# Gather and combine of a mixture of experts as fp32 products instead of pairs of rounded ones, the table of extra passes written from another queue and earlier, and two down weights loaded ahead

## The chip, the core and the metric

The kernel runs on one core of a Trainium2 chip. The metric is device time in microseconds (us) of one execution, from the first to the last instruction and the little that lies around them. It was 1443.56 us before, the median of three runs (1441.83 to 1446.32). The profile comes from one more execution.

## The reference

Two layers work on 256 tokens of width 1024 (`DEPTH = 2`, fp32 throughout). Each is a mixer (attention and a recurrent memory) and then a mixture of experts; each half ends in a layer norm. The change touches only the experts:

```python
def moe_ffn(x, router_w, router_b, w_gate, w_up, w_down, s_gate, s_up, s_down):
    scores = jax.nn.sigmoid((x @ router_w).astype(jnp.float32))
    ...                      # group-limited choice of 8 of 64 experts per token; gate = normalised score * 2.5
    def body(y, blk):
        tok, wt, e = blk
        xb = x[tok]
        hb = jax.nn.silu(xb @ w_gate[e]) * (xb @ w_up[e])
        return y.at[tok].add((hb @ w_down[e]) * wt[:, None]), None
    ...
    shared = (jax.nn.silu(x @ s_gate) * (x @ s_up)) @ s_down
    return y + shared
x = layer_norm(DN_ALPHA * x + ff, ln2_g[layer], ln2_b[layer])
```

Each of the 64 experts has three weight matrices of 1 MB (1024 x 256 twice, 256 x 1024 once), so one layer reads 64 x 3 MB of routed weights.

## The kernel before

All of the experts of one layer are done in `output_and_experts` (line 272). An expert gets 64 places (slots) for tokens. Two experts make a pair, so that their 2 x 64 slots fill 128 rows; there are 32 pairs in a layer. Four pairs share one gather and make a group, called a quad in the code: 8 quads a layer. Quad 0 is written out, quads 1 to 6 are a loop, quad 7 is written out again.

**Gather** (`pe_gather`, lines 366 to 379). A matrix `match` of zeros and ones says which token sits in which slot. For each of the 8 parts `kk` of the width and each of the 2 blocks `t` of tokens, TensorE multiplies x by `match` with 512 columns (8 experts x 64 slots). Before this, x is split once a layer into `x_high`, rounded to the type fp32r by ScalarE (`high_part`, line 667), and the rest `x_low = x - x_high`, by VectorE (`low_part`, line 783). Each product is made twice, once with each part: 8 x 2 x 2 = 32 instructions a quad. ScalarE and VectorE by turns copy the results out of PSUM (lines 691 and 836), and from the third part on TensorE waits for the copy of two parts earlier.

**A pair** (`pair` on TensorE): the up product (`pe_up`, line 363, 16 instructions with 64 columns of weights each, one expert in either half of the array), then the combine of the pair before for token block 0 (`pe_combine`, line 418), the turn of the hidden values (line 403), the combine for block 1, and the down product (`pe_down`, line 426, 8 instructions). `pe_combine` multiplies the turned `match` by the output of the pair before, 512 columns at a time, and adds up in PSUM. That output is also split, into `high` (ScalarE, lines 710 and 712) and `low` (VectorE, lines 905 and 907): 2 blocks x 2 halves x 2 parts = 8 instructions a pair. In pair 3 of a quad the gather of the next quad comes ahead of the combine.

**The weights** come over SP's queue into a ring of two pairs (`w_up`, `w_down`: places 0 and 1 for even pairs, 2 and 3 for odd ones). `refill_up(p)` waits until the up product of pair p-2 is done, `refill_down(p)` until its down product is done, in the order of a loop, lines 462 to 465.

**The table of extra passes.** An expert with more than 64 tokens needs extra passes. VectorE works their table out early in the layer (`table_i`, line 880). After the last refill SP writes it to DRAM (line 468), waits, reads it back to all partitions (line 470), and waits again. TensorE waits for that (`table_back`) and loads the number of extra passes into a register, ahead of the last pair of the layer. In the traced execution there were no extra passes.

Places in SBUF: `x_low` lies over the buffer of the layer norm (`RESID_OFFSET`), `x_high` has its own 8 KB a partition. `fetch_next` on SP (line 485) loads the first weights of layer 1 after the experts of layer 0.

Of the kernel before, what the change touches and what calls it, by code (L numbers as in the profile page):

```python
# [21 lines left out]
P = 128  # L22
D = 1024
# [220 lines left out]
def expert_semaphores(ctx, nc, layer):  # L244

    return semaphores(ctx, nc, f"experts{layer}", "router gu0 gu1 dn0 dn1")
# [10 lines left out]
def load_down(sp, k, d, layer, slot, e, sem):  # L257
    sp.dma_start(k.w_down[slot][:], d.moe_w_down[layer, bass.ds(e, 1)].rearrange("e (j p) n -> p (e j) n", p=P)).then_inc(sem, 16)


def load_early_experts(sp, k, d, layer, x, places_0_1_free):

    sp.dma_start(k.router_w[:], d.router_w[layer].rearrange("(p k) e -> p k e", k=KD)).then_inc(x.router, 16)
    sp.dma_start(k.router_b[:], d.router_b[layer:layer + 1].to_broadcast([P, N_EXP])).then_inc(x.router, 16)
    for e in range(2):
        places_0_1_free(e)
        load_up(sp, k, d, layer, e, e, x.gu0)
    for e in range(2):
        load_down(sp, k, d, layer, e, e, x.dn0)


def output_and_experts(nc, k, d, layer, x, chunks, out=None, fetch_next=None):
# [12 lines left out]
    names = ("mixed variance1 root1 normed1 tables shared_w shared_wd xT_psum xT dve x_high parts logits scores selected places "  # L285
# [3 lines left out]
             "gates matchT match_turned high_a high_b low_a low_b "  # L289
             "down_a down_b combined "  # L290
             "v_back v_load v_shifted v_match v_silu v_h v_up v_gather v_xsel_a v_xsel_b v_turned v_turned_sb v_down v_high v_low v_gates_read "
# [18 lines left out]
    high = at("out_high", [P, D], F32R, SHARED_OFFSET)  # L310
    low = at("out_low", [P, D], F32R, SHARED_OFFSET + 4 * D)
    matchT = at("matchT", [P, 4, S], F32R, SHARED_OFFSET + 8 * D)
    hT = at("hT", [P, KF * P], F32, SHARED_OFFSET + 12 * D)
# [31 lines left out]
    back = at("back", [P, MAX_OVER, 4], F32, SHARED_OFFSET + 13 * D)  # L345
    shifted = at("shifted", [P, NT, 2], F32, SHARED_OFFSET + 14 * D)
# [20 lines left out]
    def pe_gather(taken, matched):  # L367

        for kk in range(KD):
            if kk >= 2:  # L370
                nc.tensor.wait_ge((s.xsel_a, s.xsel_b)[kk % 2], taken + kk // 2)
            for t in range(NT):
                if kk == 0 and t == 1:
                    nc.tensor.wait_ge(s.match, matched)
                for part in (x_high, x_low):
                    last = nc.tensor.matmul(k.psum[:, 4 + kk % 2, :], part[:, t, kk, :],  # L376
                                            match[:, t, :, :].rearrange("p e s -> p (e s)"),
                                            start=t == 0 and part is x_high, stop=t == NT - 1 and part is x_low)
            last.then_inc((s.gather_a, s.gather_b)[kk % 2], 1)

    def pe_gather_two(bank):

        for c in range(4):
            for t in range(NT):
                for part in (x_high, x_low):
                    last = nc.tensor.matmul(k.psum[:, bank, c * P:(c + 1) * P], part[:, t, 4 * (bank - 4) + c, :],
                                            match[:, t, 0:2, :].rearrange("p e s -> p (e s)"),
                                            start=t == 0 and part is x_high, stop=t == NT - 1 and part is x_low)
# [34 lines left out]
    def pe_down(slots, half, bank):  # L423
        for j in range(KF):
            for e in range(2):
                last = nc.tensor.matmul(k.psum[e * SLOTS:(e + 1) * SLOTS, bank, :], hT[:, j * P + e * SLOTS:j * P + (e + 1) * SLOTS],  # L426
                                        k.w_down[slots[e]][:, j, half * BANK:(half + 1) * BANK],
# [8 lines left out]
    with nc.Block(no_gpsimd_drain=True) as block:  # L436
        @block.sync
        def _(sp):
            sp.dma_start(shared_w[:, 0], d.shared_w_gate[layer].rearrange("(p k) f -> p k f", k=KD)).then_inc(s.shared_w, 16)
            sp.dma_start(shared_w[:, 1], d.shared_w_up[layer].rearrange("(p k) f -> p k f", k=KD)).then_inc(s.shared_w, 16)  # L440
            for e in range(2, 4):
                load_down(sp, k, d, layer, e, e, dn[1])
# [14 lines left out]
            def refill_down(p, i, par):  # L457
                sp.wait_ge(s.down_b, p - 1)
                for j in range(2):
                    load_down(sp, k, d, layer, 2 * par + j, 4 * i + 2 * par + j, dn[par])  # L460

            with sp.Fori(1, PAIRS // 2) as i:
# [7 lines left out]
            sp.dma_start(back_i[:].rearrange("p b c -> p (b c)"),  # L470
                         k.over_dram.rearrange("b c -> (b c)").unsqueeze(0).to_broadcast([P, MAX_OVER * 4])
                         ).then_inc(s.table_back, 16)
            sp.wait_ge(s.table_back, 16)
            n_over = sp.value_load(k.over_dram[0:1, 2:3], min_val=0, max_val=MAX_OVER)
            with sp.If(n_over > 0):
                sp.wait_ge(s.combined, PAIRS)
                with sp.Fori(0, (n_over + 1) // 2) as i:
# [3 lines left out]
                    for j, e in enumerate(experts):  # L481
                        load_up(sp, k, d, layer, 2 + j, e, s.v_load)
                        load_down(sp, k, d, layer, 2 + j, e, s.v_load)
# [9 lines left out]
        def _(pe):  # L493
# [44 lines left out]
            pe.wait_ge(s.parts, NT)  # L538
# [11 lines left out]
            def pair(q, i, first=False, final=False):  # L550
# [13 lines left out]
                else:  # L564
                    pe.wait_ge(s.low_a, p)
                    pe.wait_ge(s.low_b, p)
# [29 lines left out]
                pe.wait_ge(dn[par], 32 * (turn + 1))  # L596
# [4 lines left out]
                pe_down(slots, 0, 4).then_inc(s.down_a, 1)  # L601
                pe_down(slots, 1, 7).then_inc(s.down_b, 1)
# [12 lines left out]
            pe.wait_ge(s.low_a, PAIRS)  # L615
            pe.wait_ge(s.low_b, PAIRS)
# [7 lines left out]
            with pe.If(n_over > 0):  # L624
# [4 lines left out]
                with pe.Fori(0, (n_over + 1) // 2) as i:  # L629
# [12 lines left out]
                    pe_down((2, 3), 0, 4)  # L642
                    pe_down((2, 3), 1, 7).then_inc(s.v_down, 1)
                    pe.wait_ge(s.v_low, 2 * i + 2)
# [5 lines left out]
        def _(act):  # L650
# [14 lines left out]
            def high_part(t):  # L665
                act.wait_ge(s.normed1, t + 1)
                nc.scalar.copy(x_high[:, t], k.x[:, t, :].rearrange("p (c k) -> p k c", k=KD)).then_inc(s.x_high, 1)

# [8 lines left out]
            high_part(0)  # L677
            take_xT(1)
            scores(0)
            high_part(1)  # L680
# [14 lines left out]
            def pair(q, i, first=False, final=False):  # L695
# [18 lines left out]
            for i in range(4):  # L714
# [9 lines left out]
            with act.If(n_over > 0):  # L724
                with act.Fori(0, (n_over + 1) // 2) as i:
# [8 lines left out]
                    nc.scalar.copy(high[:, 0:BANK], k.psum[:, 4, :]).then_inc(s.v_high, 1)  # L734
                    nc.scalar.copy(high[:, BANK:], turn_ps).then_inc(s.v_high, 1)
# [27 lines left out]
        def _(dve):  # L763
# [16 lines left out]
            def low_part(t):  # L780
                dve.wait_ge(s.x_high, t + 1)
                dve.wait_ge(s.normed1, t + 1)
                nc.vector.tensor_tensor(x_low[:, t], k.x[:, t, :].rearrange("p (c k) -> p k c", k=KD), x_high[:, t],
                                        ALU.subtract).then_inc(s.parts, 1)

# [13 lines left out]
            low_part(0)  # L799
            group_heads(0)  # L800
            low_part(1)
# [80 lines left out]
            def pair(q, i, first=False, final=False):  # L882
# [1435 lines left out]
```

## Time and profile before

| what | value |
|---|---|
| median of the runs | 1443.56 us |
| the profiled execution, its own time | 1440.45 us |
| its span, first to last instruction | 1438.7 us |
| mean granted TensorE clock | 0.968 |
| TensorE busy | 1345.1 us, 93% |
| VectorE, ScalarE busy | 424.6 us, 317.4 us |
| data moved by DMA | 446.24 MB, mean 310 GB/s |

The experts of the two layers take most of the span: from the first gather at 242 us to about 745 us, and from 922 us to the end. A row of the chain of waits gives the start, the length and the engine with the line; `x16` behind it counts the records in it. An fp32 product leaves two records in this trace, an fp32r product one: line 515 has 8 products in the first pair of a layer, and 16 records.

### The profile page before, as it was taken

To read this page: it belongs to the slowest core of one execution; us is meant where nothing else is said; L and a number is where in the kernel's file an instruction comes from. 1 tells how busy PE (TensorE), PEld (TensorE's weight loads), DVE (VectorE), ACT (ScalarE), POOL (GpSimd) and SP (SyncE) were. 2 spreads that over 40 slices of the span, in tenths; PEclk is the share of its full clock that TensorE was granted. 3 is DMA by queue.
4 is the path that set the end of the run, shared out by engine and by line. 5 is a ranking of instruction groups with operands and counts; after the bars stand their busy time and mean duration, and the time that the engine had idled before them with its cause. 6 is when DMAs were issued, how large, how long until landed. Compare 5 with 4: busy or idle time off the path is not lost. (4 is left out here: it accounts for less than half of the span.)

```text
span 1438.7 us, 16559 instructions
## 1 busy us (share of the span) xinstructions
PE 1345.1 (93%) x6265; PEld 672.7 (47%) x6265; DVE 424.6 (30%) x897; ACT 317.4 (22%) x670; POOL 18.2 (1%) x92
## 2 busy tenths in 40 slices
PE   7897889999999999999959879999999999999985
PEld 5665855343444434444325545544344343443432
DVE  2465527222221222212134234712212122121213
ACT  2354223111111111111112231311112111121111
POOL 1001000000000000000000000000000000000000
PEclk9998999999999999999989999999999999999997
DMA  9215025799999999999944522488999999999990
GB/s 348 91 36 206 1 77 215 283 376 397 418 417 417 419 416 419 417 418 418 415 169 154 191 109 97 195 337 364 408 417 418 418 417 419 418 417 419 416 383 32
DMA packets 93651, 446.24 MB, mean 310 GB/s; under 512 B 9972, under 2 KB 12455, under 8 KB 60327
## 3 DMA queue, kind: packets, MB, share of 16 engines
q1 hardware_dynamic: 93606, 445.64, 76.9%
q8 instruction: 29, 0.48, 0.1%
q14 instruction: 16, 0.12, 0.0%
HBM read 444.57 MB, written 1.05 MB: 310 GB/s over the span
## 5 line engine op out<-in xcount | busy, mean ns | idle before, releaser
L363 PE MATMUL psum<-w_up_ring,moe_x_selected 128*64 128x512 f32 x2048 | 455.0, 597 | 16.4 <-issue 16.4
L363 PEld LDWEIGHTS psum<-w_up_ring,moe_x_selected 128*64 128x64 f32 x2048 | 148.5, 138 | 311.0 <-issue 311.0
L426 PE MATMUL psum<-w_down_ring,moe_hT 128*64 128x512 f32 x1024 | 233.9, 598 | 0.9 <-ACT moe_hT L705 0.9
L887 DVE SCALAR_TENSOR_TENSOR moe_h<-moe_silu,moe_slot_gate,psum 128x256 f32<-128x256 f32 x64 | 30.7, 480 | 398.6 <-ACT moe_silu L698 398.6
L426 PEld LDWEIGHTS psum<-w_down_ring,moe_hT 128*64 128x64 f32 x1024 | 67.9, 136 | 134.4 <-issue 133.0
L698 ACT ACTIVATE moe_silu<-psum 128x256 f32<-128x256 f32 x64 | 24.6, 384 | 426.4 <-PE psum L363 426.4
L418 PE MATMUL psum<-moe_out_high,moe_matchT 128*128 128x512 f32 x256 | 113.9, 445 | 0.0
L905 DVE TENSOR_TENSOR moe_out_low<-psum,moe_out_high 128x512 fp32r<-128x512 f32 x64 | 44.3, 692 | 232.7 <-ACT moe_out_high L710 232.7
L376 PE MATMUL psum<-moe_match,moe_x_high 128*128 128x512 f32 x256 | 108.6, 424 | 0.0
L418 PE MATMUL psum<-moe_out_low,moe_matchT 128*128 128x512 f32 x256 | 101.3, 396 | 0.0
L376 PE MATMUL psum<-moe_match,moe_x_low 128*128 128x512 f32 x256 | 101.0, 395 | 0.0
L710 ACT CAST moe_out_high<-psum 128x512 fp32r<-128x512 f32 x64 | 37.5, 585 | 146.2 <-PE psum L426 146.2
L418 PEld LDWEIGHTS psum<-moe_out_high,moe_matchT 128*128 128x128 f32 x256 | 48.1, 188 | 44.9 <-issue 38.9
L836 DVE COPY moe_x_selected<-psum 128x512 f32<-128x512 f32 x64 | 44.3, 692 | 76.4 <-PE psum L376 76.4
L376 PEld LDWEIGHTS psum<-moe_match,moe_x_high 128*128 128x128 f32 x256 | 48.0, 187 | 37.1 <-DVE moe_x_selected L836 14.1
L907 DVE TENSOR_TENSOR moe_out_low<-psum,moe_out_high 128x512 fp32r<-128x512 f32 x64 | 44.3, 692 | 65.6 <-ACT moe_out_high L712 65.6
L1861 PE MATMUL psum<-w_up_ring,mixed_transposed 128*128 128x512 f32 x128 | 58.7, 614 | 4.5 <-PEq L72 4.5
L691 ACT COPY moe_x_selected<-psum 128x512 f32<-128x512 f32 x64 | 37.5, 587 | 91.6 <-PE psum L376 91.6
L712 ACT CAST moe_out_high<-psum 128x512 fp32r<-128x512 f32 x64 | 37.5, 585 | 72.4 <-PE psum L426 72.4
L376 PEld LDWEIGHTS psum<-moe_match,moe_x_low 128*128 128x128 f32 x256 | 48.2, 188 | 8.0 <-issue 0.5
L418 PEld LDWEIGHTS psum<-moe_out_low,moe_matchT 128*128 128x128 f32 x256 | 48.4, 189 | 6.4 <-issue 0.5
L1000 PE MATMUL psum<-x_transposed,w_up_ring 128*128 128x256 f32 x192 | 43.8, 391 | 4.5 <-PEq L72 3.7
(490 smaller groups left out, 1115.7 us busy)
## 6 DMA issues: line engine op xcount, KB each, us to landing
w_up_ring<-in_moe_w_gate SPq DMA_DIRECT2D x128, 1024.0 KB, 11.2
w_up_ring<-in_moe_w_up SPq DMA_DIRECT2D x128, 1024.0 KB, 13.3
w_down_ring<-in_moe_w_down SPq DMA_DIRECT2D x128, 1024.0 KB, 12.6
w_up_ring<-in_ev_w_in SPq DMA_DIRECT2D x4, 2048.0 KB, 12.2
w_up_ring<-in_od_w_in SPq DMA_DIRECT2D x4, 2048.0 KB, 10.4
w_up_ring<-in_ev_w_out SPq DMA_DIRECT2D x2, 2048.0 KB, 9.6
w_up_ring<-in_od_w_out SPq DMA_DIRECT2D x2, 2048.0 KB, 7.6
ln_gain_bias<-in_ln_g SPq DMA_DIRECT2D x4, 512.0 KB, 9.0
```

Source lines behind the costliest of these rows:

```text
L363: last = nc.tensor.matmul(k.psum[e * SLOTS:(e + 1) * SLOTS, 6, :], xsel[:, kk, own:own + SLOTS], up_view(slots[e], kk), start=kk == 0, sto ...
L376: last = nc.tensor.matmul(k.psum[:, 4 + kk % 2, :], part[:, t, kk, :], match[:, t, :, :].rearrange("p e s -> p (e s)"), start=t == 0 and p ...
L418: last = nc.tensor.matmul(k.psum[:, 2 * t + half, :], matchT[:, i, t * P:(t + 1) * P], o[:, half * BANK:(half + 1) * BANK], start=begin an ...
L426: last = nc.tensor.matmul(k.psum[e * SLOTS:(e + 1) * SLOTS, bank, :], hT[:, j * P + e * SLOTS:j * P + (e + 1) * SLOTS], k.w_down[slots[e]] ...
L691: nc.scalar.copy(xsel[:, 2 * c, :], k.psum[:, 4, :]).then_inc(s.xsel_a, 1)
L710: nc.scalar.copy(high[:, 0:BANK], k.psum[:, 4, :]).then_inc(s.high_a, 1)
L712: nc.scalar.copy(high[:, BANK:], turn_ps).then_inc(s.high_b, 1)
L836: nc.vector.tensor_copy(xsel[:, 2 * c + 1, :], k.psum[:, 5, :]).then_inc(s.xsel_b, 1)
L905: nc.vector.tensor_tensor(low[:, 0:BANK], k.psum[:, 4, :], high[:, 0:BANK], ALU.subtract).then_inc(s.low_a, 1)
L907: nc.vector.tensor_tensor(low[:, BANK:], turn_ps, high[:, BANK:], ALU.subtract).then_inc(s.low_b, 1)
L1000: last = nc.tensor.matmul(place, w[:, kk, (c % GH) * P:(c % GH + 1) * P], k.xT[:, kk, :], start=kk == 0, stop=kk == KD - 1)
L1861: last = nc.tensor.matmul(k.psum[:, 2 * t + half, :], k.mixT[:, c, t * P:(t + 1) * P], columns_of(k, 2 + half)[:, c, :], start=begin and c ...
```

## The change

`x_high` and `x_low` are gone, and so are `high` and `low`. The gather multiplies x itself, which is fp32 and read with a stride of 8 elements, by an fp32 `match`; the combine multiplies an fp32 `matchT` by an fp32 output `y`. The output is copied out of PSUM once, one half by ScalarE, the other by VectorE. The table's two DMAs are issued by ScalarE, behind its work for pairs 0 and 1 of the layer. The down weights of experts 4 and 5 (pair 2) go to two places of their own, one where `x_high` was, the other over the layer norm's buffer; they are loaded behind the layer norm's tables. The down weights of pair 4 take ring places 0 and 1, which are then free since pair 0. Quads 0 and 1 of the refills are written out, and the loop of the refills begins at 3.

```diff
-    x_low = at("x_low", [P, NT, KD, P], F32R, RESID_OFFSET)
-    x_high = sb("x_high", [P, NT, KD, P], F32R)
-    match = sb("match", [P, NT, 8, SLOTS], F32R)
+    extra_down = [sb("w_down_extra0", [P, KF, D]), at("w_down_extra1", [P, KF, D], F32, RESID_OFFSET)]
+    match = sb("match", [P, NT, 8, SLOTS])
...
-                for part in (x_high, x_low):
-                    last = nc.tensor.matmul(k.psum[:, 4 + kk % 2, :], part[:, t, kk, :],
-                                            match[:, t, :, :].rearrange("p e s -> p (e s)"),
-                                            start=t == 0 and part is x_high, stop=t == NT - 1 and part is x_low)
+                last = nc.tensor.matmul(k.psum[:, 4 + kk % 2, :], k.x[:, t, kk:D:KD],
+                                        match[:, t, :, :].rearrange("p e s -> p (e s)"), start=t == 0, stop=t == NT - 1)
...
-            for o in (high, low):
-                last = nc.tensor.matmul(k.psum[:, 2 * t + half, :], matchT[:, i, t * P:(t + 1) * P],
-                                        o[:, half * BANK:(half + 1) * BANK], start=begin and o is high, stop=True,
-                                        skip_group_check=True)
+            last = nc.tensor.matmul(k.psum[:, 2 * t + half, :], matchT[:, i, t * P:(t + 1) * P],
+                                    y[:, half * BANK:(half + 1) * BANK], start=begin, stop=True, skip_group_check=True)
...
+            load_down(sp, extra_down[0][:], d, layer, 4, x.dn_extra)
+            load_down(sp, extra_down[1][:], d, layer, 5, x.dn_extra)
...
+            refill_up(2, 1, 0)
+            refill_up(3, 1, 1)
+            refill_down(3, 1, 1, 2)
+            refill_up(4, 2, 0)
+            refill_down(4, 2, 0, 1)
+            refill_up(5, 2, 1)
+            refill_down(5, 2, 1, 4)
+            with sp.Fori(3, PAIRS // 2) as i:
                 for par in range(2):
                     refill_up(2 * i + par, i, par)
-                    refill_down(2 * i + par, i, par)
-
-            sp.wait_ge(s.table_sb, 1)
-            sp.dma_start(k.over_dram, table_i[:]).then_inc(s.table_dram, 16)
-            sp.wait_ge(s.table_dram, 16)
-            sp.dma_start(back_i[:] ...).then_inc(s.table_back, 16)
+                    refill_down(2 * i + par, i, par, 2 * i + par - 1)
...
-            high_part(0)
             take_xT(1)
             scores(0)
-            high_part(1)
             scores(1)
...
-                nc.scalar.copy(high[:, 0:BANK], k.psum[:, 4, :]).then_inc(s.high_a, 1)
-                act.wait_ge(s.down_b, p + 1)
-                nc.scalar.copy(high[:, BANK:], turn_ps).then_inc(s.high_b, 1)
+                nc.scalar.copy(y[:, 0:BANK], k.psum[:, 4, :]).then_inc(s.out_a, 1)
...
+            pair(0, 0, first=True)
+            act.wait_ge(s.table_sb, 1)
+            act.dma_start(k.over_dram, table_i[:]).then_inc(s.table_dram, 16)
+            pair(0, 1, first=True)
+            act.wait_ge(s.table_dram, 16)
+            act.dma_start(back_i[:] ...).then_inc(s.table_back, 16)
...
-            low_part(0)
             group_heads(0)
-            low_part(1)
             group_heads(1)
...
-                dve.wait_ge(s.high_a, p + 1)
-                nc.vector.tensor_tensor(low[:, 0:BANK], k.psum[:, 4, :], high[:, 0:BANK], ALU.subtract).then_inc(s.low_a, 1)
-                dve.wait_ge(s.high_b, p + 1)
-                nc.vector.tensor_tensor(low[:, BANK:], turn_ps, high[:, BANK:], ALU.subtract).then_inc(s.low_b, 1)
+                dve.wait_ge(s.down_b, p + 1)
+                nc.vector.tensor_copy(y[:, BANK:], turn_ps).then_inc(s.out_b, 1)
```

First place: TensorE in the last pair of the first quad, at the end of its gather and the first half of a combine. Before; the two gather rows (L376) stand there 16 times in turn.

```order
L376 MATMUL psum<-moe_match,moe_x_high 128x512
L376 MATMUL psum<-moe_match,moe_x_low 128x512
L396 MATMUL psum<-moe_quad_gates,moe_match_bf 64x3 x16
L418 MATMUL psum<-moe_out_high,moe_matchT 128x512
L418 MATMUL psum<-moe_out_low,moe_matchT 128x512
L418 MATMUL psum<-moe_out_high,moe_matchT 128x512
L418 MATMUL psum<-moe_out_low,moe_matchT 128x512
L403 MATMUL psum<-identity,moe_h 128x128 x2
```

The same place with the change, from the up product on:

```order
L361 MATMUL psum<-w_up_ring,moe_x_selected 64x512 x16
L373 MATMUL psum<-moe_match,x_tokens 128x512 x16
L390 MATMUL psum<-moe_quad_gates,moe_match_bf 64x3 x16
L411 MATMUL psum<-moe_out,moe_matchT 128x512 x2
L397 MATMUL psum<-identity,moe_h 128x128 x2
L411 MATMUL psum<-moe_out,moe_matchT 128x512 x2
L418 MATMUL psum<-w_down_ring,moe_hT 64x512 x8
```

The 32 gather products have become 16, the 4 of each half of a combine 2; nothing else has moved on TensorE.

Second place: SP's queue at the end of the experts of a layer, before (L258 is the refill of down weights, L468 and L470 are the table's way to DRAM and back, L474 loads the count into a register):

```order
L258 DMA w_down_ring<-in_moe_w_down 128x2x1024
L462 REGISTER_ALU
L462 COMPARE_AND_BRANCH
L468 DMA overflow_table<-moe_table_i 32x4 [waits evp_lat]
L470 DMA moe_back_i<-overflow_table 128x128 [waits evp_g_psum]
L474 TENSOR_LOAD overflow_table [waits evp_tap]
```

With the change the table's DMAs stand on ScalarE, here from the output copy of pair 0 to that of pair 1 and the silu of pair 2:

```order
L705 COPY moe_out<-psum 128x512 [waits gdn_st_psum]
L709 DMA overflow_table<-moe_table_i 32x4 [waits evp_rows]
L693 ACTIVATE moe_silu<-psum 128x256 [waits mla_scores]
L700 COPY moe_hT<-psum 128x256 [waits mla_turned]
L703 COPY moe_matchT<-psum 128x512 [waits mla_act_ssq]
L705 COPY moe_out<-psum 128x512 [waits gdn_st_psum]
L712 DMA moe_back_i<-overflow_table 128x128 [waits evp_lat_psum]
L693 ACTIVATE moe_silu<-psum 128x256 [waits mla_scores]
```

They have moved from behind 30 pairs of refills to the first two pairs of the layer, and from SP to ScalarE. (The names of semaphores in brackets are those of their first user; the numbers are used again.)

## Rows read from the trace of the kernel before

**Rows 1.** The page: TensorE's busy time, and GB/s by DMA in 40 slices.

```profile
PE 1345.1 (93%) x6265; PEld 672.7 (47%) x6265; DVE 424.6 (30%) x897; ACT 317.4 (22%) x670; POOL 18.2 (1%) x92
...
GB/s 348 91 36 206 1 77 215 283 376 397 418 417 417 419 416 419 417 418 418 415 169 154 191 109 97 195 337 364 408 417 418 418 417 419 418 417 419 416 383 32
```

**Rows 2.** Chain of waits, one quad of layer 1: start, length, what.

```profile
1224.63 8.04 PE psum L376 x32
...
1233.02 1.15 PE psum L418 x4
...
1234.38 0.92 PE psum L418 x4
1235.30 3.58 PE psum L426 x16
1238.89 6.87 PE psum L363 x32
...
1284.54 8.02 PE psum L376 x32
```

**Rows 3.** Chain of waits, start of layer 1's experts: fp32 products of 128 columns.

```profile
921.77 7.95 PE psum L376 x32
...
936.99 7.06 PE psum L515 x16
...
971.21 3.43 PE psum L547 x8
```

**Rows 4.** Who waited for whom: TensorE's longest in total, and a gather's.

```profile
PE psum L363 <- issue: 16.4, 2, 8.5
...
PEld psum L376 <- DVE moe_x_selected L836: 14.1, 48, 0.4
```

**Rows 5.** Chain of waits, end of layer 1.

```profile
1385.80 15.78 DMA overflow_table<-moe_table_i
...
1401.59 2.79 DMA moe_back_i<-overflow_table
1404.38 1.00 issue
...
1422.83 0.48 PE psum L418 x2
```

**Rows 6.** Timeline, last pair of layer 0, then of layer 1, with refills ahead.

```profile
727.12 9.10 PE L363 MATMUL psum<-w_up_ring,moe_x_selected 128*64 128x512 f32 x32 [8.46 <-issue]
...
1380.17 0.38 SPq L253 DMA_DIRECT2D w_up_ring<-in_moe_w_up  x1
...
1384.69 0.90 SPq L258 DMA_DIRECT2D w_down_ring<-in_moe_w_down  x2
...
1405.38 9.59 PE L363 MATMUL psum<-w_up_ring,moe_x_selected 128*64 128x512 f32 x32 [7.91 <-issue]
```

**Rows 7.** Timeline, routing of layer 1: ScalarE, then VectorE.

```profile
909.90 2.13 ACT L667 CAST moe_x_high<-x_tokens 128x1024 fp32r<-128x1024 f32 x1
913.08 0.22 ACT L671 ACTIVATE moe_score<-psum 128x64 f32<-128x64 f32 x1 [1.06 <-PE psum L509]
...
912.11 2.04 DVE L783 TENSOR_TENSOR moe_x_low<-x_tokens,moe_x_high 128x1024 fp32r<-128x1024 f32 x1 [0.32 <-DVE moe_top L790]
914.07 0.21 DVE L788 TENSOR_TENSOR moe_biased<-moe_score,router_b_sb 128x64 f32<-128x64 f32 x1
```

**Rows 8.** Groups by form: weight loads and a copy of the gather, strided loads of x.

```profile
L376 PEld LDWEIGHTS psum<-moe_match,moe_x_low 128*128 128x128 f32 x256 | 48.2, 188 | 8.0 <-issue 0.5
...
L836 DVE COPY moe_x_selected<-psum 128x512 f32<-128x512 f32 x64 | 44.3, 692 | 76.4 <-PE psum L376 76.4
...
L502 PEld LDWEIGHTS psum<-identity,x_tokens 128*128 128x128 f32 x32 | 4.2, 194 | 4.7 <-DVE x_tokens L214 3.7 <-issue 1.0
```

**Rows 9.** Issues of weights in the last two pairs of layer 1, us to landing.

```profile
w_up_ring<-in_moe_w_up SPq DMA_DIRECT2D x2, 1024.0 KB, 14.2
w_down_ring<-in_moe_w_down SPq DMA_DIRECT2D x2, 1024.0 KB, 15.2
```

More of the change, by code:

```diff
@@ L244, in expert_semaphores @@
 def expert_semaphores(ctx, nc, layer):
-    return semaphores(ctx, nc, f"experts{layer}", "router gu0 gu1 dn0 dn1")
+    return semaphores(ctx, nc, f"experts{layer}", "router gu0 gu1 dn0 dn1 dn_extra")
 def load_up(sp, k, d, layer, slot, e, sem):
@@ L254, in load_up, with load_down @@
                  d.moe_w_up[layer, bass.ds(e, 1)].rearrange("e (p k) f -> p e (k f)", k=KD)).then_inc(sem, 16)
-def load_down(sp, k, d, layer, slot, e, sem):
-    sp.dma_start(k.w_down[slot][:], d.moe_w_down[layer, bass.ds(e, 1)].rearrange("e (j p) n -> p (e j) n", p=P)).then_inc(sem, 16)
+def load_down(sp, place, d, layer, e, sem):
+    sp.dma_start(place, d.moe_w_down[layer, bass.ds(e, 1)].rearrange("e (j p) n -> p (e j) n", p=P)).then_inc(sem, 16)
 def load_early_experts(sp, k, d, layer, x, places_0_1_free):
@@ L268, in load_early_experts @@
     for e in range(2):
-        load_down(sp, k, d, layer, e, e, x.dn0)
+        load_down(sp, k.w_down[e][:], d, layer, e, x.dn0)
 def output_and_experts(nc, k, d, layer, x, chunks, out=None, fetch_next=None):
     ctx = ExitStack()
-    names = ("mixed variance1 root1 normed1 tables shared_w shared_wd xT_psum xT dve x_high parts logits scores selected places "
+    names = ("mixed variance1 root1 normed1 tables shared_w shared_wd xT_psum xT dve logits scores selected places "
              "table_sb table_dram "
@@ L309, in output_and_experts @@
     shared_w = at("shared_weights", [P, 2, KD, FE], F32, SHARED_OFFSET)
[L310 to L313, printed above, removed]
+    y = at("out", [P, D], F32, SHARED_OFFSET)
+    matchT = at("matchT", [P, 4, S], F32, SHARED_OFFSET + 4 * D)
+    hT = at("hT", [P, KF * P], F32, SHARED_OFFSET + 8 * D)
     shared_wd = k.mixT[:].rearrange("p (j c) t -> p j (c t)", j=KF)
@@ L384, in pe_gather_two @@
             for t in range(NT):
[L385 to L388, printed above, removed]
+                last = nc.tensor.matmul(k.psum[:, bank, c * P:(c + 1) * P], k.x[:, t, 4 * (bank - 4) + c:D:KD],
+                                        match[:, t, 0:2, :].rearrange("p e s -> p (e s)"), start=t == 0, stop=t == NT - 1)
         return last
@@ L441, in _ @@
             for e in range(2, 4):
-                load_down(sp, k, d, layer, e, e, dn[1])
+                load_down(sp, k.w_down[e][:], d, layer, e, dn[1])
             for e in range(2, 4):
@@ L482, in _ @@
                         load_up(sp, k, d, layer, 2 + j, e, s.v_load)
-                        load_down(sp, k, d, layer, 2 + j, e, s.v_load)
+                        load_down(sp, k.w_down[2 + j][:], d, layer, e, s.v_load)
             if fetch_next is not None:
@@ L595, in pair @@
                 pe.wait_ge(s.turned_sb, p + 1)
-                pe.wait_ge(dn[par], 32 * (turn + 1))
+                if first and i == 2:
+                    down_places = extra_down
+                    pe.wait_ge(x.dn_extra, 32)
+                else:
+                    down_places = [k.w_down[slot] for slot in slots]
+                    pe.wait_ge(dn[par], 32 * (turn + 1) if par or beginning else 32 * turn)
                 if first and i == 1:
@@ L733, in _ @@
                     act.wait_ge(s.v_down, i + 1)
-                    nc.scalar.copy(high[:, 0:BANK], k.psum[:, 4, :]).then_inc(s.v_high, 1)
-                    nc.scalar.copy(high[:, BANK:], turn_ps).then_inc(s.v_high, 1)
+                    nc.scalar.copy(y[:, 0:BANK], k.psum[:, 4, :]).then_inc(s.v_out_a, 1)
             nc.scalar.activation(w.early[:], w.ln_eps[:], ACT.Sqrt)
@@ L778, in _ @@
                 scale_shifted(nc, k, w1, t).then_inc(s.normed1, 1)
[L780 to L784, printed above, removed]
             def group_heads(t):
@@ L946, in _ @@
                                                    ALU.mult).then_inc(s.v_h, 1)
-                    dve.wait_ge(s.v_high, 2 * i + 2)
-                    nc.vector.tensor_tensor(low[:, 0:BANK], k.psum[:, 4, :], high[:, 0:BANK], ALU.subtract).then_inc(s.v_low, 1)
-                    nc.vector.tensor_tensor(low[:, BANK:], turn_ps, high[:, BANK:], ALU.subtract).then_inc(s.v_low, 1)
+                    dve.wait_ge(s.v_down, i + 1)
+                    nc.vector.tensor_copy(y[:, BANK:], turn_ps).then_inc(s.v_out_b, 1)
             dve.wait_ge(s.tables, 32)
```

50 lines of the change are left out of this document (23 added, 27 removed).

## The prediction, written before the changed kernel was run

> **What bounds the kernel now.** I read the page first. TensorE is busy for 93% of the span, and the DMA engines move about 418 GB/s through both stretches of experts [rows 1]. Two resources look full, so the next question is which of them waits. The list of waits says that TensorE waited 16.4 us ahead of an up product, two times in all [rows 4], and no wait of TensorE on a weight is longer than that. The reader is to see there that the transfers keep up, if only just: 8 experts of 3 x 1024 KB are 25.2 MB, at 418 GB/s 60.2 us, and a quad takes 1284.54 - 1224.63 = 59.91 us [rows 2]. The chain of waits then shows that these 59.91 us are TensorE's own work without a gap: gather, combine, down and up products follow each other, each piece beginning where the one before ends. So in the experts an instruction added on TensorE is paid in full, and one removed pays in full only down to the 60 us of the transfers. ScalarE (22%) and VectorE (30%) have room. The second thing to see is the end of each layer: the chain leaves TensorE for the table's DMA, which lands 15.78 us after its issue, behind the weights in the same queue, and TensorE stands for 7.91 us in layer 1 and 8.46 us in layer 0 [rows 5, 6].
>
> **What an fp32 product costs.** The change halves the number of the gather's and the combine's instructions but changes their kind, so everything hangs on the price of one product of each kind, 128 rows by 128 columns against 512. An fp32r product stands in four combine products in 0.92 us, 0.23 us each [rows 2]. An fp32 product of that shape is not in the gather or the combine, but the shared expert has it: 4 products (8 records) take 3.43 us, 0.858 each; 8 products (16 records) take 7.06, 0.88 each [rows 3]. So fp32 costs 3.7 times what fp32r costs, and replaces two: 0.86 for 0.46. The 0.20 us that 7.06 has over 8 x 0.858 = 6.86 is the change from the up product's 64 columns to 128; the combine shows the same surcharge with fp32r, 1.15 against 0.92 [rows 2], so I leave it in place.
>
> The Trainium skill has two statements on this. "FP8 and Floating Point Precision", TensorE Precision Notes, says that a true fp32 product passes four times through the array (high and low parts of both operands), while the reduced kind is read and cut to fewer bits. The ratio 3.7 in the trace agrees. "Perfetto Trace Analysis", Engine Utilization, says in a footnote that the matmul peak is halved for low-high fp32. By the first the sum is the one below, by the second that of the third rival.
>
> **Gather.** 16 fp32 products and the surcharge are 16 x 0.858 + 0.2 = 13.93 us, against 8.04 and 8.02 before [rows 2]: +5.90. There are 7 of these in each layer, 14 x 5.90 = +82.6. The first gather of a layer follows a product of 128 columns and took 7.95 [rows 3]: 13.72 - 7.95 = +5.77, twice, +11.5. Together **+94.1**. The copies out of PSUM do not hold it up: TensorE now spends 1.72 us on a part, and ScalarE and VectorE copy every second one each, the slower of them in 692 ns [rows 8]; the 14.1 us of waits on the copies [rows 4] are inside the 8.03 and go, which the sum has counted. The x that is loaded as weights is now read with a stride. The transposes of x (L502) load the same way, 194 ns a load against 188 for the contiguous x_low [rows 8], and a load has 430 ns of product to lie under: I take zero. Exposed it would be up to 32 x 0.19 = 6 us a gather, 97 us.
>
> **Combine.** 4 fp32 products and one surcharge, 3.43 + 0.21 = 3.64 us, against 1.15 + 0.92 = 2.07 [rows 2]: +1.57. If the surcharge went with the fp32r kind, it would be 3.43 - 2.07 = +1.36. Of the two I take 1.57, since the surcharge shows at L515 too. It comes 31 times a layer inside the pairs: 62 x 1.57 = **+97.3**. The last combine of a layer ends on VectorE's chain: the first half is 0.86 for 0.48 [rows 5], +0.38, and the last one, with two shared products ahead, comes some 0.6 later than VectorE would be ready for it. About 1 us a layer, **+2**.
>
> **Copies of the output.** Four steps in a row (two casts, two differences) become two, one on each engine. TensorE asks for them after the next up product, 6.87 us later [rows 2], so they were hidden and are hidden still: zero. If that cover were gone, it would be a gain.
>
> **The table.** It goes from behind the last refill to ScalarE, after pairs 0 and 1. VectorE has it ready before its own work for pair 0. TensorE's stall goes, 7.91 + 8.46 = 16.4 us; and the up product behind the stall took 9.59 and 9.10 us for 6.87 [rows 2, 6], which gives another 4.9 (18.69 - 2 x 6.87). What is late next: the weights of the last pair. Its up weights were issued by 1380.6 and land within about 14.2 us, its down weights at 1384.7 and within 15.2 [rows 6, 9], so at about 1395 and 1400; the up product would begin at 1397.5 and the down product at about 1408. Neither is late. The load of the count into TensorE's register stays: 1.00 us between the table's landing and the up product [rows 5]. I leave 1.0 us in each layer (0 if it lies under the products, more if it drains the array). Net 21.3 - 2 = **-19.3**. On ScalarE the issues cost some 0.4 us each, as on SP. Behind its wait for the first DMA stands the silu of pair 2; that DMA has all of pair 1 to land, 14 us and more, and then another 7 of the up product. Even at 15.78 it is in time: zero.
>
> **Ahead of the experts.** Without the two casts of x (2.13) and two differences (2.04) the routing is earlier. Of that only what stood before the scores counts: the second score was ready at 913.30, VectorE took it at 914.07, when low_part was out of the way [rows 7]. That is 0.8, and ScalarE's cast delays a copy of the transposed x by some 0.2: **-2** for two layers. Between 0 and, if all of one cast and one difference were on the path, -8.
>
> **The two down weights ahead.** 2 MB go out after the layer norm, when the queue is nearly empty (the slice at 24 GB/s or the 169 to 191 around it [rows 1] show such hollows), and leave the pairs 2 and 3 with 2 MB less to catch up. TensorE waited for no weight there. Zero, and the transfers have more room in all: a quad of 59.9 + 5.9 + 6.3 = 72.1 us needs 349 GB/s.
>
> **Sum**, on the profiled execution's own 1440.45 us: +94.1 +97.3 +2 -19.3 -2 = +172.1, so 1612.6. The median of the runs shown lies 3.1 us above that execution, so the forecast is **1615 us**, 12% slower. From the bounds: surcharges not there, -13 (combine) and -3 (gather); the routing gains 6 more; the table gives nothing, +19.
>
> **Rivals.**
> 1. *The stall stays.* The chain's DMA row speaks of the table, but if the last weights or the register load held the pair, the early table would save nothing: 1615 + 19 = 1634. For it: the transfers run at their limit until just then. Against: the landings above. 6%.
> 2. *Strided weights are exposed.* +61 to +97 us by 0.12 to 0.19 us for each of 512 records: about 1690. Against: rows 8. 2%.
> 3. *An fp32 product of 128 columns costs one record, 0.43 us; faster than before.* Then the x16 of line 515 would be 16 products. The gather would be 16 x 0.43 + 0.2 = 7.1 for 8.0, the combine 1.93 for 2.07: 16 x -0.95 and 62 x -0.14 = -24, with -21 for table and routing 1395, and 1398 on the scale of the median. It decides if two fp32r products cost more than one fp32 product. Against: line 515 is called with 8 rows and leaves 16 records; and the 8 rows by 2 experts of an up product, side by side in the array, take 6.87, again 0.86 a step. 3%. (The footnote on half the rate in the Trainium skill's "Perfetto Trace Analysis" speaks for this rival.)
> 4. *The transfers set the pace.* 60.2 us of transfer against 59.9 of a quad is close. If TensorE's records hid 6 us of waiting a quad, 96 us of the added work would be absorbed: about 1520. Against: no idle time before the up products except at the table, and up and down products take the same in each quad. 4%.
>
> **How the numbers follow.** My forecast has 85%, with its own range from 1595 to 1627. The range of 8 in 10 is 1594 to 1632; it takes in most of the first rival's case. This kernel can be told from no change at about 0.3%, 4 us. Faster: rival 3 alone, 3%. Same: 1%. Slower: the rest, 96%.
>
> **What would show it.** The profile should have 16 gather products (32 records) in 13.7 to 13.9 us, two half combines of 1.9 and 1.7, a quad of 72 us, and the up product unchanged at 6.87. DMA falls to about 350 GB/s in the quads. Ahead of the last pair there is a gap of about 1 us, and its up product takes 6.9. No record of a cast of x, a `high` or a `low` is left. I am wrong if the gather stays near 8 us, if TensorE shows idle time in quads, or if a wait on ScalarE's table appears in front of pair 2's hidden values.

## The result, and the profile after

The changed kernel takes 1611.15 us, the median of 4 runs (1611.06 to 1612.5), against 1442.69 us for the kernel before (4 runs, 1440.41 to 1446.32). The ratio is 1.117, with a 95% interval from 1.114 to 1.119: 12% slower. The forecast was 1615 us, range 1594 to 1632. The profiled execution took 1611.08 us, its span is 1609.4 us.

The page after, the lines that answer to [rows 1]:

```profile
PE 1533.6 (95%) x6265; PEld 745.7 (46%) x6265; DVE 372.4 (23%) x829; ACT 272.1 (17%) x602; POOL 18.2 (1%) x92
...
GB/s 312 81 60 157 1 311 107 382 269 396 324 313 401 293 418 296 418 291 374 332 187 116 216 53 300 118 376 275 395 318 314 399 294 419 295 418 295 375 331 61
```

TensorE is 188.5 us busier. The number of its records has not changed, 6265: half as many gather and combine products leave two records each. The transfers, flat at 418 GB/s in the middle of each layer's experts before, now swing there between 291 and 419.

The chain of waits of one quad of layer 1 after the change, with start and length, answers to [rows 2]:

```profile
1439.17 14.06 PE psum L373 x32
1453.23 0.35 PE psum L390 x16
1453.58 1.91 PE psum L411 x4
...
1455.71 1.72 PE psum L411 x4
1457.43 3.58 PE psum L418 x16
1461.02 6.87 PE psum L361 x32
...
1511.25 14.06 PE psum L373 x32
```

The reader is to see three things. The gather (L373) takes 14.06 us for 8.03. The two halves of a combine (L411) take 1.91 and 1.72 for 1.15 and 0.92. Down (L418) and up (L361) take what they took, 3.58 and 6.87. From gather to gather it is 72.08 us for 59.91.

The chain at the start of layer 1's experts, which answers to [rows 3]:

```profile
994.70 3.50 PE psum L505 x16
998.20 5.39 PE psum L511 x10
...
1003.84 2.77 PE psum L511 x6
1006.61 13.73 PE psum L373 x32
```

And at the end of the layer, which answers to [rows 5]:

```profile
1572.88 3.58 PE psum L418 x16
1576.46 6.87 PE psum L361 x32
...
1590.77 1.92 PE psum L542 x4
1592.68 1.72 PE psum L411 x4
```

The last pair begins where the pair before it ends, and its up product takes 6.87 us, as in the pairs before it. The table's DMAs are now on ScalarE's queue. The first row is the queue on the page, with packets and MB; the other two are the issues, with KB each and us from issue to landing:

```profile
q10 hardware_dynamic: 384, 0.13, 0.1%
...
moe_back_i<-overflow_table ACTq DMA_DIRECT2D x2, 64.0 KB, 8.2
overflow_table<-moe_table_i ACTq DMA_DIRECT2D x2, 0.5 KB, 3.3
```

For the rest I need a measure that the mixers ahead of the experts don't blur: their start and length vary by 1 to 3 us between executions of kernels that are the same there. I take the start of the first gather product of a layer to the start of the first shared product behind its last pair, in the timeline, and call it the expert stretch. The timeline puts the first product of a gather 0.56 us ahead of where the chain of waits has the gather begin when it is fp32r (921.21 and 921.77), and 0.16 us when it is fp32 (1006.45 and 1006.61). So between a kernel with fp32r gathers (before, e1, e3, e6, e8, e9) and one with fp32 gathers the true difference is 0.4 us larger than the table shows:

| kernel | stretch, layer 0 and 1, us | median of runs | ratio to before (95%) |
|---|---|---|---|
| before | 499.7, 499.6 | 1442.7 | |
| changed | 584.3, 584.3 | 1611.2 | 1.117 (1.114 to 1.119) |
| e1, early table alone | 488.7, 488.7 | 1416.7 and 1418.7 | 0.982 (0.980 to 0.985), 0.983 (0.981 to 0.984) |
| e2, fp32 gather alone | 544.7, 544.4 | 1531.1 | 1.061 (1.059 to 1.063) |
| e3, fp32 combine alone | 539.0, 539.0 | 1521.1 | 1.055 (1.053 to 1.057) |
| e4, changed with the late table | 586.3, 585.8 | 1616.0 | 1.120 (1.117 to 1.122) |
| e5, changed without the loads ahead | 584.3, 584.3 | 1612.6 | 1.118 (1.116 to 1.120) |
| e6, e1 without the low parts | 482.6, 482.6 | 1407.5 | 0.974 (0.972 to 0.977) |
| e7, e5 with x in contiguous rows | 583.4, 583.4 | 1610.6 | 1.117 (1.115 to 1.119) |
| e8, table late on ScalarE | 490.4, 490.2 | 1423.2 | 0.986 (0.984 to 0.988) |
| e9, table early on SP | 488.9, 488.8 | 1418.7 | 0.983 (0.982 to 0.985) |

### The profile page after: what moved, and what is told of

It reads as the page before. It is cut to its first block and busy times, and to the rows that moved or that the text cites. A ratio compares the mean times of both kernels' runs of the same rounds, so it can differ in the third digit from the quotient of the medians.

```text
span 1609.4 us, 16345 instructions
## 1 busy us (share of the span) xinstructions
PE 1533.6 (95%) x6265; PEld 745.7 (46%) x6265; DVE 372.4 (23%) x829; ACT 272.1 (17%) x602; POOL 18.2 (1%) x92
## 5 line engine op out<-in xcount | busy, mean ns | idle before, releaser
L361 PE MATMUL psum<-w_up_ring,moe_x_selected 128*64 128x512 f32 x2048 | 450.4, 592 | 0.0
L361 PEld LDWEIGHTS psum<-w_up_ring,moe_x_selected 128*64 128x64 f32 x2048 | 147.0, 137 | 291.2 <-issue 291.2
L411 PE MATMUL psum<-moe_out,moe_matchT 128*128 128x512 f32 x512 | 247.0, 605 | 0.0
L418 PE MATMUL psum<-w_down_ring,moe_hT 128*64 128x512 f32 x992 | 226.5, 598 | 0.9 <-ACT moe_hT L700 0.9
L373 PE MATMUL psum<-moe_match,x_tokens 128*128 128x512 f32 x512 | 225.6, 598 | 0.0
L373 PEld LDWEIGHTS psum<-moe_match,x_tokens 128*128 128x128 f32 x512 | 159.5, 314 | 67.5 <-issue 11.4
L418 PEld LDWEIGHTS psum<-w_down_ring,moe_hT 128*64 128x64 f32 x992 | 65.7, 136 | 153.1 <-issue 151.7
L897 DVE COPY moe_out<-psum 128x512 f32<-128x512 f32 x64 | 44.3, 692 | 398.3 <-PE psum L418 398.3
L411 PEld LDWEIGHTS psum<-moe_out,moe_matchT 128*128 128x128 f32 x512 | 87.3, 190 | 100.7 <-issue 100.4
L705 ACT COPY moe_out<-psum 128x512 f32<-128x512 f32 x64 | 37.5, 586 | 195.2 <-PE psum L418 195.2
L1928 PE MATMUL psum<-w_up_ring,x_transposed 128*128 128x512 f32 x96 | 41.8, 593 | 0.9 <-DVE win_pr L1204 0.9
L989 PEld LDWEIGHTS psum<-x_transposed,w_up_ring 128*128 128x128 f32 x192 | 37.5, 196 | 10.9 <-issue 4.4
L1850 PEld LDWEIGHTS psum<-w_up_ring,mixed_transposed 128*128 128x128 f32 x128 | 24.4, 195 | 33.5 <-issue 33.5
L511 PE MATMUL psum<-moe_shared_weights,x_transposed 128*128 128x512 f32 x64 | 31.5, 644 | 0.0
```

What stands on the lines that cost most here:

```text
L361: last = nc.tensor.matmul(k.psum[e * SLOTS:(e + 1) * SLOTS, 6, :], xsel[:, kk, own:own + SLOTS], up_view(slots[e], kk), start=kk == 0, sto ...
L373: last = nc.tensor.matmul(k.psum[:, 4 + kk % 2, :], k.x[:, t, kk:D:KD], match[:, t, :, :].rearrange("p e s -> p (e s)"), start=t == 0, sto ...
L511: last = nc.tensor.matmul(k.psum[:, 1 + t, :], k.xT[:, kk, t * P:(t + 1) * P], shared_w[:, :, kk, :], start=kk == 0, stop=kk == KD - 1)
L705: nc.scalar.copy(y[:, 0:BANK], k.psum[:, 4, :]).then_inc(s.out_a, 1)
L897: nc.vector.tensor_copy(y[:, BANK:], turn_ps).then_inc(s.out_b, 1)
L989: last = nc.tensor.matmul(place, w[:, kk, (c % GH) * P:(c % GH + 1) * P], k.xT[:, kk, :], start=kk == 0, stop=kk == KD - 1)
```

## The experiments

**e1: the early table alone, on the kernel before.**

```diff
-            sp.wait_ge(s.table_sb, 1)
-            sp.dma_start(k.over_dram, table_i[:]) ...        # and the read-back, behind the last refill
+            pair(0, 0, first=True)                           # ScalarE
+            act.wait_ge(s.table_sb, 1)
+            act.dma_start(k.over_dram, table_i[:]).then_inc(s.table_dram, 16)
+            pair(0, 1, first=True)
+            act.wait_ge(s.table_dram, 16)
+            act.dma_start(back_i[:] ...).then_inc(s.table_back, 16)
```

> The kernel before with the table's two DMAs alone moved to ScalarE behind pairs 0 and 1; all else as before. Theory (the stall of the last pair was the table and nothing else): the idle 8.46 + 7.91 us go, and so does the slow up product behind them (4.9 us), 1442.7 - 21.3 = 1421 us, with no gap ahead of the last pair. Rival (weights of the last pair, or the register load, hold it): the stall stays or shrinks by a part, 1430 to 1443.

Measured: 1416.7 us, and 1418.7 in a second set of runs. The expert stretch is 11.0 us shorter in each layer, 22 in all, for 21.3 expected. The medians differ by 25.3 and 24.5 us; the 2 to 4 us beyond the stretches lie ahead of the first gather and in the mixer between the layers, where nothing was changed and where executions of one kernel differ by as much. The end of its chain has no gap and no slow up product:

```profile
1379.67 3.58 PE psum L426 x16
1383.26 6.87 PE psum L363 x32
```

The table was the whole of the stall. With e9, which measures the same, this is the fastest kernel of the study that computes the reference, 1.8% faster than before and 12% faster than the changed kernel.

Most of the 4.9 us of slow up product go with TensorE's clock (behind a short stall the product takes 7.09 us, e3). Here are the stall of layer 1 in the kernel before and the first part of the up product behind it, each with its length, the busy times, and then the granted clock, the DMA share and GB/s:

```profile
1397.50:1405.30 7.80, 0.00 (x0) 0.00 (x0) 0.69 (x1) 0.58 (x1) 0.00 (x0) 0.67 0.34 130
1405.38:1410.00 4.62, 4.62 (x12) 1.64 (x14) 0.00 (x0) 0.00 (x0) 0.00 (x0) 0.50 0.01 4
```

The clock granted fell during the stall, was 0.50 (1.2 of 2.4 GHz) when the product began, and 0.95 over the rest of it (1410 to 1415 us). Layer 0 shows 0.64 and 0.50 in the same places.

**e2: the fp32 gather alone**, the gather's lines of the change on the kernel before: no `x_high` and `x_low`, an fp32 `match`, x read with a stride.

> The kernel before with the gather alone made of fp32 products of x; combine, table and weights as before. Theory (products paid in full, and the stall of the last pair shrinks because longer groups of pairs relieve the weight queue): 14 x 6.0 + 2 x 5.8 = +96 us, less 0 to 16 of the stall, 1523 to 1539, nearer the lower end if the queue has emptied. Rival (terms simply add): 1442.7 + 96 = 1539 with the stall of 16.4 us still there. Rival (transfers hid waits inside the records): under 1500.

Measured: 1531.1 us, in the middle of the first theory's range. The stretch of layer 0 grows by 45.0 us, 45.4 from chain to chain. The gathers alone should cost 5.78 + 7 x 6.03 = 48.0, so 2.6 us of the stall has gone. The timeline, the up products of the last pair in layer 0 of e2:

```profile
772.87 8.56 PE L361 MATMUL psum<-w_up_ring,moe_x_selected 128*64 128x512 f32 x32 [6.50 <-issue]
```

The wait is 6.50 us for the 8.46 of before, and the product 8.56 for 9.10 [rows 6], together 2.5 us less. The queue is less full: the table lands in 13.9 us for 16. The last quad has no gather, so its pairs are as short as before; that the backlog grows again there would explain why so much of the stall is left, but no row shows it.

**e3: the fp32 combine alone**, the combine's lines of the change on the kernel before.

> The kernel before with the combine alone made of fp32 products of an unsplit output; gather, table and weights as before. Theory (paid in full, stall shrinks): 62 x 1.56 + 2 = +98.5 us, less 12 to 21 of stall and slow product, since every pair is now 14.5 us and the queue's backlog ahead of the last pair is shorter, 1520 to 1529. Rival (terms add): 1541 with the stall still there.

Measured: 1521.1 us. The stretch grows by 39.3 us. Six quads of layer 1 take 66.04 us each for 59.89 before, so a combine costs 1.54 us more in the mean, a little less than the 1.56 that its own rows give. The turn between its halves has become shorter in the last pair of a quad, here before and then in e3:

```profile
1272.86 0.29 PE psum L403 x2
```

```profile
1147.41 0.22 PE psum L402 x2
```

31 combines at 1.54 are 47.7 us; the missing 8.4 are stall again. The up product of the last pair in e3, in layer 1:

```profile
1485.42 7.09 PE L362 MATMUL psum<-w_up_ring,moe_x_selected 128*64 128x512 f32 x32 [2.30 <-DMA moe_back_i<-overflow_table]
```

The idle time fell by 6.2 and 5.6 us in the two layers, and the slow product by 2.0 and 2.5 (7.09 for 9.10 and 9.59), together 8.2 and 8.1. Every pair is now about 14.4 us long, so the table has that much more time, and the granted clock stayed at 1.00 in the pause. The terms of e2 and e3 therefore don't add up with the stall of the kernel before; they do with the stall out of the way: e1's 488.7 + 48.0 + 47.7 = 584.4 for 584.3 in the changed kernel.

**e4: the changed kernel with its table back on SP behind the last refill.**

> The changed kernel with the table's DMAs back on SP behind the last refill. Theory (with pairs of 14.3 to 14.5 us the table lands about when the last pair begins): its write is issued at about 1563.3 us, lands 10.3 later as the down weights do, the read-back and the register load add 3 to 4, so it is done at about 1577.5 against the last pair's 1576.5, a stall of 0 to 3 us a layer, 1611 to 1617. Rival (the early table is worth the full 21 us here too): 1632.

Measured: 1616.0 us, 5 above the changed kernel, and 2.0 and 1.6 us a layer in the stretch. The last pair's up product in both layers:

```profile
816.12 7.09 PE L361 MATMUL psum<-w_up_ring,moe_x_selected 128*64 128x512 f32 x32 [1.85 <-issue]
```

```profile
1583.62 7.09 PE L361 MATMUL psum<-w_up_ring,moe_x_selected 128*64 128x512 f32 x32 [1.35 <-DMA moe_back_i<-overflow_table]
```

So the same edit is worth 22 us of stretch on the kernel before and 3.6 us here. The slower products had hidden most of the stall already.

**e5: the changed kernel without the two down weights ahead**, the refills in the old loop.

> The changed kernel without the two down weights ahead: no extra places, refills in the old loop. Theory (no wait on weights there, so nothing to gain): from the first gather to the last shared product of a layer 584.3 us as in the changed kernel, total 1611 +- 3. Rival (the loads ahead save a wait in pairs 2 or 3, or cost one by crowding the queue): 584.3 plus or minus 2 or more, with a wait of TensorE on a weight in pairs 2 to 5.

Measured: 1612.6 us, and a stretch equal to the changed kernel's within 0.05 us. The loads ahead neither gain nor cost.

**e6: e1 without the low parts.** This leaves the remainders `x_low` and `out_low` out of the result; `x_low` is no longer made, `out_low` is made and not used.

```diff
-                for part in (x_high, x_low):
+                for part in (x_high,):
...
-            for o in (high, low):
+            for o in (high,):
```

> The kernel before with the early table of e1 and without the products of the low parts in gather and combine (the remainders x_low and out_low are left out of the result). TensorE loses 32 fp32r products a group of four pairs, 32 x 0.23 = 7.4 us of 59.9. Theory (transfers are at their limit of about 418 GB/s, 60.2 us for the 25.2 MB of a group): TensorE waits on weights instead, the experts of a layer stay at 485 to 490 us as in e1 (488.7), total 1410 to 1418. Rival (TensorE alone is the bound and the transfers could go faster): 8 x 7.4 = 59 us less a layer, 430 us, total about 1300.

Measured: 1407.5 us; the stretch falls by 6.1 us, not by 59. TensorE is idle now, and the list of its waits names a weight:

```profile
PE psum L363 <- DMA w_up_ring<-in_moe_w_up: 36.0, 23, 2.6
```

The transfers hold their rate, GB/s in 40 slices:

```profile
GB/s 346 103 1 248 1 4 295 219 404 416 417 418 418 418 418 417 418 418 418 417 311 158 189 119 61 238 283 403 418 418 417 418 418 416 418 418 417 417 418 125
```

And in layer 1 the chain of waits now passes through transfers of weights, at 1176, 1235 and 1296 us; the second:

```profile
1234.53 20.79 DMA w_up_ring<-in_moe_w_up
```

From the third quad to the seventh the quads take 58.5 to 61.9 us, 60.4 in the mean, against 60.2 from the rate and the bytes. The same quads take 59.84 in e1 and 59.9 before, with twice the products in gather and combine. So those kernels were already at the floor of the transfers, even a little below it, which the weights loaded ahead allow for a while. The 6.1 us that e6 gains come from the first two quads of a layer, 59.7 and 55.6 us for e1's 63.4 and 59.9, before that lead is used up. By this, faster products in gather and combine can give the kernel before no more than about 6 us a layer beyond the stall. TensorE's own work also shrank by less than the expected 7.4 us a quad: a gather takes 5.7 us (1202.20 to 1207.88), since it now waits for the copies out of PSUM.

**e7: e5 with x copied into contiguous fp32 rows for the gather.**

> The kernel of e5 with x copied once a layer by ScalarE into fp32 rows that lie together, from which the gather loads its weights (as x_high did, but unrounded). Theory (a strided load of 0.31 us lies under 0.43 us of product, only the first of a gather is seen): a gather takes 13.9 us for 14.06, the whole is within 2 us of e5. Rival (the stride costs in every record): the gather falls to 13.7 or less and the experts of a layer by 3 us or more.

Measured: 1610.6 us, the stretch 0.9 us shorter. Weight loads of the gather by form, in the changed kernel and then in e7 (busy us, mean ns), and e7's gather in the chain:

```profile
L373 PEld LDWEIGHTS psum<-moe_match,x_tokens 128*128 128x128 f32 x512 | 159.5, 314 | 67.5 <-issue 11.4 <-DVE moe_match L819 0.5
```

```profile
L373 PEld LDWEIGHTS psum<-moe_match,moe_x_turned 128*128 128x128 f32 x512 | 96.1, 190 | 127.1 <-issue 127.1
```

```profile
1510.19 13.93 PE psum L373 x32
```

The load of the gather takes 314 ns for 190, and costs 0.13 us a gather, that of one load: 124 ns. The other 31 lie under the products. The stride alone is not the whole cause: the transposes of x (L498) load the same slices of x, with the same stride, in 193 ns in the changed kernel. What makes the gather's loads slower than these stays open.

**e8: the table on ScalarE's queue, but late**, its write behind pair 29 and its read-back behind the silu of pair 30.

> The kernel before with the table's DMAs on ScalarE's queue but late: the write behind pair 29, about when SP issued it, the read-back behind the silu of pair 30. Theory (the other queue alone frees the table from the weights): the write lands 3 us after its issue as in e1, the read-back 3 to 8 after its own, done 11 to 16 us after pair 29 against 12.8 for the start of the last pair: a stall of 0 to 4 us a layer, 1418 to 1428. Rival (it has to be early, since the 16 DMA engines are full whatever the queue): the write takes 12 to 16 us here too and the stall stays at 8 us or grows, 1440 to 1450.

Measured: 1423.2 us. The two issues and the start of the last up product in layer 1:

```profile
1378.16 0.40 ACTq L718 DMA_DIRECT2D overflow_table<-moe_table_i  x1
...
1385.02 0.34 ACTq L722 DMA_DIRECT2D moe_back_i<-overflow_table  x1
...
1392.05 1.51 PE L363 MATMUL psum<-w_up_ring,moe_x_selected 128*64 128x512 f32 x6 [1.12 <-issue]
```

With the same refills in SP's queue, the write lands in 5.6 us (median of the two) instead of 16, and the stall is 1.1 us, 1.4 in layer 0. "DMA: Bandwidth & Descriptors" of the Trainium skill (Queues, rings and completion order) says that SP and ScalarE have a ring of their own on each DMA engine, and that an engine serves its rings by turns, a packet at a time. By that rule a small DMA on the other queue need not wait for all of the weights; the 5.6 us here, and 3.3 in the changed kernel, agree.

**e9: the table early, but on SP**: the write ahead of the first refill, the read-back behind the up refill of pair 3.

> The kernel before with the table kept on SP but early: its write ahead of the refill for pair 2, its read-back behind the up refill of pair 3; the first two refills written out. Theory (being early is enough, whatever the queue): the write lands in about 3 us in the empty queue, SP never waits for it, no stall of the last pair, as e1 within 3 us, 1414 to 1421. Rival (the queue matters): SP waits on the write behind weights and the refills of pair 3 come late, TensorE waits on them early in the layer, 1425 or more.

Measured: 1418.7 us, with stretches of 488.9 and 488.8 us; e1 beside it, in the same set of runs:

> The kernel of e1 once more beside e9, for the comparison on one chip: 1414 to 1421 us.

1418.7 us and 488.7 us. The two are the same. The write lands in 1.3 us; the read-back, issued behind the up refill of pair 3, takes 12.4:

```profile
overflow_table<-moe_table_i SPq DMA_DIRECT2D x2, 0.5 KB, 1.3
```

Early, the queue does not matter; late, it does (e8). Being early takes the whole stall, the other queue alone most of it.

## Why the prediction was right

**What bounds the kernel**: right. TensorE's products are paid in full (e1 + e2's + e3's terms give 584.4 for 584.3), and the floor of the transfers at 60.2 us a quad, which I had computed from the rate alone, is there (e6, 60.4 in the mean of five quads). The fourth rival, waits hidden in the records, is out: nothing was absorbed.

**The price of an fp32 product**: right. 0.858 us from line 547 gave 13.72 us for a gather behind a product of 128 columns, and it took 13.73. The third rival (one record a product) would have had 7. The 1.72 us for two products in the combine, 0.86 each, are 3.7 times the 0.23 of an fp32r product. With this agree the four passes for true fp32 in the Trainium skill's "FP8 and Floating Point Precision" (TensorE Precision Notes); half the rate, as in the footnote in the Trainium skill's "Perfetto Trace Analysis" (Engine Utilization), does not.

**Gather**: +94.1 forecast, 14 x 6.03 + 2 x 5.78 = +96.0 measured. The 0.13 a gather above my 13.93 is the first load (e7), which I had put at zero. My evidence for zero, the 194 ns of the transposes' loads with the same stride [rows 8], did not carry over: the gather's loads take 314 ns. The second part of the argument, that a load lies under 430 ns of product, did hold, and the 4 to 6 us a gather of the second rival are not there.

**Combine**: 3.64 us forecast, 1.91 + 1.72 = 3.63 measured. Keeping the surcharge of the change from 64 to 128 columns was the right choice of the two bounds: 1.36 instead of 1.57 would have been 13 us short. Over a quad a combine costs 1.54 more, not 1.57 (e3), which makes 1.8 us less in all than my +97.3. A quad came out at 72.08 for 72.1; that this is so close is luck, since 0.13 too little for the gather and 0.13 too much for four combines cancel. The end of layer 1 costs 0.8 us more, for 1 forecast.

**The table**: the mechanism was right (e1), the size a little low. I left 1 us in each layer for the register load; the last pair begins without a gap in the changed kernel and in e1, so that load lies under the products ahead of it. The stall's 21.3 us go whole, 21.9 in the stretches of e1. What the sum did not say is whose gain it is: with the slow products alone the stall would have shrunk to 1.4 and 1.9 us (e4). So the first rival was priced too high: beside the slow products a stall left in place costs 4 to 5 us (e4), not 19. The sum is right because the order of the edits does not change their total.

**Ahead of the experts**: wrong, -2 forecast and some 0.4 gained. The routing on VectorE has its choice of experts ready 0.95 us earlier in layer 0 and 0.55 in layer 1, but between the turn of x (L498) and the gather TensorE has the logits (3.5 us) and 8 shared products (5.39 + 2.77), and these fill the time. From the second turn of x to the gather in the chain it is 1006.61 - 992.95 = 13.66 us in the changed kernel, 921.77 - 907.90 = 13.87 before, and 0.2 less in layer 0 too. I named the cover for other edits and did not look for it here. This is read from the traces; no experiment took the shared products away.

**The loads ahead**: zero forecast, zero measured (e5). The slice at 24 GB/s that I named is not in [rows 1]; the slices between the layers' experts read 169, 154, 191, 109 and 97.

The sum was 1612.6 on the scale of the profiled execution, 1611.1 came. The four differences named, +1.9 (gather), -1.8 (combine), -2.6 (table) and +1.6 (routing), lead from the one to 1611.7. That the rest is so small is chance, since the mixers vary by 1 to 3 us; that the forecast was good to 0.2% owes something to terms that cancel. The median's distance of 3.1 us to the profiled execution, which I added, was the chance of one run.

## What to carry to other kernels

Price a product by its kind from a row of the same shape elsewhere in the trace, and count products, not records: two fp32r products were 0.46 us where one fp32 product is 0.86. Keep the surcharges at changes of shape apart from the price, since they stay when the kind changes. The worth of a stall's removal belongs to the kernel around it: the same early table gave 22 us where the pairs were short and 3.6 where they were long. A small transfer behind a full queue can be issued earlier or on another queue; earlier took all of the stall here, the other queue most of it. Before making a busy engine faster, work out the floor of the resource beside it: here a quad of 59.9 us was already no longer than the 60.2 us that its weights take. When two kinds of kernel are compared by record starts, see whether the kinds start their records alike: 0.4 us of difference was in that.

## What the runs showed of the hardware that I had not expected

- Behind a stall of 6.1 to 8.5 us the last up product was slow (8.56 to 9.59 us for 6.87; e2 and before), with a granted clock of 0.50 to 0.64 in its first 4 us. Behind one of 1.1 to 2.3 us it was not (7.09 in the timeline, where an undisturbed one has 7.04; e3, e4, e8), at a clock of 1.00. The length of the stall alone does not decide: in e6, where TensorE waits again and again, an up product behind a wait of 2.3 us took 8.67 us, with a clock of 0.65 in its first 4.6 us.
- Between the landing of the table and the up product lie 1.0 us in which TensorE waits for nothing that the profile shows (before, e2, e3, e4); I take them for the register load of the count. When products were still ahead of it nothing of it could be seen (changed kernel, e1).
- The same slices of x, read with a stride of 8 elements, took 314 ns to load for the gather and 193 ns for the transposes; lying together, the gather's took 190 (changed kernel, e7).
- The read-back of 64 KB to 128 partitions took 8.2 us from ScalarE's queue beside running weights, 2.8 us from SP's queue when that had just emptied, and 12.4 from SP's queue behind weights (e9). The write of 0.5 KB took 1.3 us in an empty queue, 3.1 to 5.6 on the other queue, and 10.8 to 16.0 behind the weights (e4, e3, e2, before).
